# Feed-forward row blocks of later chunks transposed by DMA, and residual rows of the first stage kept on chip

## The diff under test

In stage A the residual rows are no longer loaded: there are eight row buffers, each loaded once, read by the norm and then added into and stored. A buffer is loaded again when its row block is stored. The second chunk's rows are loaded when all weights have landed; they are squared behind the first chunk's up-projection, and transposed on TensorE behind the last two down-projection groups of the first chunk. From the third chunk of A and the second chunk of C on, ScalarE issues a transposing DMA from hbf straight to hT for each row block, once the up-projection is through with hT; VectorE then multiplies hT by the norm's weight in place. Both feed-forward stages share the code; C keeps its loads.

```diff
-            self.xres = [at("xres%d" % i, [128, D], F32, 192512 + 4096 * i) for i in range(4)]
-            self.xslot = [g % 4 for g in range(NSUB)]
+            self.xres = self.xin + [at("xin%d" % (4 + i), [128, D], F32, 192512 + 4096 * i) for i in range(4)]
+            self.xin = self.xres
+            self.xslot = [g % 8 for g in range(NSUB)]
...
+    def sp_rows(self, e, last):
+
+        e.wait_ge(self.s_w2[1], 16 * 6)
+        for i in range(NCH):
+            for gl in range(4 * i + 4, min(4 * i + 8, NSUB)):
+                self.sp_load_x(e, gl)
+            if i + 1 == NCH:
+                last()
+            for gl in range(4 * i, 4 * i + 4):
+                self.sp_store(e, gl)
...
+    def by_pe(self, g):
+
+        return g < 8 or self.g0 <= g < self.g0 + 4
+
+    def turned(self, e, g):
+
+        if self.by_pe(g):
+            e.wait_ge(self.F.tp, g + 1 if g < 8 else 8 + g - self.g0 + 1)
+        else:
+            e.wait_ge(self.F.dt[g % 2], 16 * ((g - 8) // 2 + 1 if g < NSUB else 12 + (g - NSUB - 4) // 2 + 1))
...
-                elif q < 4:
-                    self.pe_transposes(e, 4 * i + 4 + q)
+                elif i == 0:
+                    for g in ((4, 5), (6, 7))[q - 6] if q >= 6 else ():
+                        self.pe_transposes(e, g)
...
+    def act_turn(self, e, g):
+
+        F, s = self.F, g % 4
+        e.wait_ge(F.hbf, g + 1)
+        e.wait_ge(F.pb, NFF * (g // 4))
+        e.dma_start_transpose(out=self.hT[:, :, s * 128:(s + 1) * 128], in_=self.hbf[g % 2][:, :]).then_inc(F.dt[g % 2], 16)
+
...
-            if self.p:
-                for s in range(4):
+            if i == 0:
+                for g in range(4, 8):
+                    self.act_norm(e, g)
+            for s in range(4):
+                if i > 0 and not self.last_chunk(i):
+                    for q in ((0, 1), (2,), (3,), ())[s]:
+                        self.act_turn(e, 4 * i + 4 + q)
+                if self.p:
                     self.act_fin(e, 4 * i + s)
...
     def dve_evac(self, e, g):
         s = g % 4
-        e.wait_ge(self.F.tp, g + 1)
-        e.tensor_tensor(out=self.hT[:, :, s * 128:(s + 1) * 128], in0=self.tp_of(g)[:, :, :],
+        h = self.hT[:, :, s * 128:(s + 1) * 128]
+        self.turned(e, g)
+        e.tensor_tensor(out=h, in0=self.tp_of(g)[:, :, :] if self.by_pe(g) else h,
                         in1=self.K.gfm[self.p][:, :].unsqueeze(2).to_broadcast([128, 8, 128]), op=ALU.mult).then_inc(self.F.hT, 1)
+
+    def dve_second(self, e, q):
+
+        if q == 5:
+            self.dve_norm(e, 4)
+            self.dve_norm(e, 5)
+        if q == 6:
+            for g in (4, 5):
+                self.dve_evac(e, g)
+                self.dve_norm(e, g + 2)
+        if q == 7:
+            self.dve_evac(e, 6)
+            self.dve_evac(e, 7)
```

More of the change, by code:

```diff
@@ L67, in __init__ @@
         self.tp, self.hT = sem("tp"), sem("hT")
+        self.dt = [sem("dt0"), sem("dt1")]
         self.pa, self.pb, self.sil, self.aT = sem("pa"), sem("pb"), sem("sil"), sem("aT")
@@ L102, in __init__ @@
             self.sil = [at("sil%d" % i, [128, 512], F32, 188416 + 2048 * i) for i in range(2)]
-            self.xres = [at("xres%d" % i, [128, D], F32, 192512 + 4096 * i) for i in range(4)]
-            self.xslot = [g % 4 for g in range(NSUB)]
+            self.xres = self.xin + [at("xin%d" % (4 + i), [128, D], F32, 192512 + 4096 * i) for i in range(4)]
+            self.xin = self.xres
+            self.xslot = [g % 8 for g in range(NSUB)]
+            self.NST = 4
         else:
@@ L118, in __init__ @@
             self.s_fg, self.s_sq2, self.s_ms2, self.s_rstd2, self.s_fin = [sem(n) for n in ("fg", "sq2", "ms2", "rstd2", "fin")]
+            self.NST = 3
         self.NX = len(self.xres)
@@ L124, in __init__ @@
         self.s_w2 = [sem("w2h0"), sem("w2h1")]
-        self.s_xin = [sem("xin%d" % i) for i in range(4)]
-        self.s_xr = [sem("xr%d" % i) for i in range(self.NX)]
-        self.s_st = [sem("st%d" % i) for i in range(self.NX)]
+        self.s_xin = [sem("xin%d" % i) for i in range(len(self.xin))]
+        self.s_xr = [sem("xr%d" % i) for i in range(self.NX)] if p else None
+        self.s_st = [sem("st%d" % i) for i in range(self.NST)]
     def banks(self, es):
@@ L175, in sp_load_x @@
         earlier = [q for q in range(gl) if self.xslot[q] == sl]
-        if earlier:
+        if self.p == 0 and gl >= 8:
+            self.sp_stored(e, gl - 8)
+        if self.p and earlier:
             e.wait_ge(self.F.hbf, self.g0 + earlier[-1] + 1)
@@ L191, in sp_store @@
             e.wait_ge(self.F.xadd, self.added(self.g0 + gl))
-        e.dma_start(out=rows(self.dst, gl), in_=self.xres[n][:, :]).then_inc(self.s_st[n], 16)
+        e.dma_start(out=rows(self.dst, gl), in_=self.xres[n][:, :]).then_inc(self.s_st[gl % self.NST], 16)
+    def sp_rows(self, e, last):
[7 more added lines that the diff above has]
+                self.sp_store(e, gl)
     def sp_body(self, e, last):
         ahead = self.NX - 1
-        if self.p == 0:
-            e.wait_ge(self.s_wg[3], 16 * 3)
         for gl in range(4, 8):
             self.sp_load_x(e, gl)
-        if self.p == 0:
-            e.wait_ge(self.s_w2[0], 16 * 6)
         for gl in range(ahead):
@@ L215, in sp_stored @@
     def sp_stored(self, e, gl):
-        e.wait_ge(self.s_st[gl % self.NX], 16 * (gl // self.NX + 1))
+        e.wait_ge(self.s_st[gl % self.NST], 16 * (gl // self.NST + 1))
     def sp_all_stored(self, e):
-        for gl in range(NSUB - self.NX, NSUB):
+        for gl in range(NSUB - self.NST, NSUB):
             self.sp_stored(e, gl)
@@ L345, in act_body @@
                 e.activation(out=self.sil[n % 2][:, :], in_=self.pa[n % 2][:, :], func=AF.Silu).then_inc(F.sil, 1)
-                if f in (12, 14, 16, 18) and not self.last_chunk(i):
+                if f in (12, 14, 16, 18) and not self.last_chunk(i) and i > 0:
                     self.act_norm(e, 4 * i + 4 + (f - 12) // 2)
-            if self.p:
-                for s in range(4):
+            if i == 0:
[6 more added lines that the diff above has]
+                if self.p:
                     self.act_fin(e, 4 * i + s)
@@ L356, in dve_norm @@
         e.wait_ge(self.F.rstd, g + 1)
-        if g >= 2:
-            e.wait_ge(self.F.tp, g - 1)
+        if g in (self.g0, self.g0 + 1):
+            if self.p:
+                e.wait_ge(self.F.dt[g % 2], 16 * 12)
+        else:
+            self.turned(e, g - 2)
         e.tensor_scalar(out=self.hbf[g % 2][:, :], in0=self.xin[self.xslot[gl]][:, :], scalar1=self.rstd[:, gl:gl + 1],
@@ L385, in dve_body @@
                                 op=ALU.mult).then_inc(F.aT, 1)
-                if f in (16, 18) and nxt:
+                if f in (16, 18) and nxt and i > 0:
                     self.dve_norm(e, 4 * i + 4 + (f - 16) // 2)
@@ L394, in dve_body @@
                 e.wait_ge(F.py, 8 * i + q + 1)
-                if h == 0:
+                if h == 0 and self.p:
                     e.wait_ge(self.s_xr[gl % self.NX], 16 * (gl // self.NX + 1))
@@ L400, in dve_body @@
                     between(q)
+                elif i == 0:
+                    self.dve_second(e, q)
                 elif q < 4:
@@ L1351, in sp_prog @@
         e.dma_start(out=K.gfm[1][:, :], in_=dr["f2g"]).then_inc(K.s_gfm[1], 16)
-        A.sp_body(e, lambda: B.sp_first(e, A))
+        A.sp_rows(e, lambda: B.sp_first(e, A))
         B.sp_body(e, A, M)
```

## What the kernel has to compute

```python
def swiglu(h, w1, w3, w2):
    return (jax.nn.silu(h @ w1) * (h @ w3)) @ w2

x = x + 0.5 * swiglu(rmsnorm(x, ffn1_norm_g[l]), ffn1_w1[l], ffn1_w3[l], ffn1_w2[l])    # stage A
x = x + hybrid_mixer(rmsnorm(x, mix_norm_g[l]), w_in[l], fox_f_bias[l], sgu_ln_g[l],    # stages B, D
                     sgu_ln_b[l], sgu_w_s[l], sgu_b_s[l], mix_out_g[l], w_out[l])
x = x + 0.5 * swiglu(rmsnorm(x, ffn2_norm_g[l]), ffn2_w1[l], ffn2_w3[l], ffn2_w2[l])    # stage C
return rmsnorm(x, final_norm_g)
# x is (8, 4096, 1024) float32, the hidden width D_FF is 2816
```

## Baseline

| what | value |
|---|---|
| median of the timed runs | 2833.05 us |
| profiled execution: its own time | 2827.26 us |
| profiled execution: span of the slowest core | 2825.7 us |
| TensorE matmuls busy | 2731.4 us, 97% |
| VectorE busy | 913.6 us, 32% |
| ScalarE busy | 1009.0 us, 36% |
| hardware DMA queue | 192.79 MB, 21.2% of 16 engines |
| software DMA queue | 39.93 MB, 9.0% of 16 engines |
| granted clock of the profiled core | 0.994 |

### Its profile

The page is one execution under the profiler, slowest core; times in us unless marked ns, Lnnn a source line. Parts: engine busy times, 40 slices in busy tenths (PEclk is TensorE's granted clock), DMA queues, the critical chain, the costliest instruction groups (busy, mean ns, idle before and its releaser), DMA issues.

```text
span 2825.7 us, 46615 instructions; the slowest of 8 cores (2817.5 to 2825.7 us)
## 1 busy us (share of the span) xinstructions
PE 2731.4 (97%) x17224; PEld 1344.4 (48%) x17224; DVE 913.6 (32%) x1415; ACT 1009.0 (36%) x1411; POOL 352.9 (12%) x533
## 2 busy tenths in 40 slices
PE   6999999999999999998899999989999999999998
PEld 2444444444444444445555555544444444444443
DVE  2222222222221478876332211122232322323322
ACT  1110211201111255545789999952112121121211
POOL 3000000000000244443110000120010000000000
PEclk9999999999999999999999999999999999999999
DMA  9822021020212643346432112378211202102011
GB/s 180 164 82 90 1 90 67 23 90 15 75 48 62 140 130 122 122 119 171 120 112 82 55 47 69 90 158 171 75 38 53 90 8 82 65 26 90 16 45 53
DMA packets 95179, 235.70 MB, mean 83 GB/s; under 512 B 10736, under 2 KB 46192, under 8 KB 94448
## 3 DMA queue, kind: packets, MB, share of 16 engines
q1 hardware_dynamic: 80720, 192.79, 21.2%
q0 software_dynamic: 14240, 39.93, 9.0%
HBM read 204.59 MB, written 68.03 MB: 96 GB/s over the span
## 4 chain that ended last, share of the span: by engine, by line
PE 81%; ACT 6%; issue 4%; DVE 3%; POOL 3%; DMA 2%; DVEq 0%; ACTq 0%; POOLq 0%; SPq 0%; another core or an unknown queue 0%
PE A_py L33 11%; PE C_py L33 11%; PE C_pb L33 11%; PE C_pa L33 11%; PE A_pa L33 10%; PE A_pb L33 10%; PE D_pS L33 6%; ACT D_PT L1237 6%; PE B_pP L33 4%; PE D_pO L33 3%; PE D_pY L33 3%; DMA A_W<-f1w 2%; POOL B_gr L622 1%; DVE D_xres L1288 1%; DVE B_yb L840 1%
## 5 line engine op out<-in xcount | busy, mean ns | idle before, releaser
L1237 ACT ACTIVATE D_PT<-D_pS 128x1024 bf16<-128x1024 f32 (+1 forms) x576 | 518.9, 950 | 59.2 <-PE D_pS L33 33.6
L345 ACT ACTIVATE A_sil<-A_pa 128x512 f32<-128x512 f32 x176 | 105.2, 598 | 772.5 <-PE A_pa L33 772.5
L33 PE MATMUL A_pa<-A_hT,A_W 128*128 128x512 bf16 x1408 | 336.0, 382 | 11.4 <-DMA A_W<-f1w 9.8
L33 PE MATMUL A_pb<-A_hT,A_W 128*128 128x512 bf16 x1408 | 333.3, 380 | 0.0
L33 PE MATMUL A_py<-A_W2h,A_aT 128*128 128x512 bf16 x1408 | 310.6, 379 | 0.1
L384 DVE TENSOR_TENSOR A_aT<-A_sil,A_pb 128x512 bf16<-128x512 f32 x176 | 121.1, 688 | 493.0 <-PE A_pb L33 493.0
L345 ACT ACTIVATE C_sil<-C_pa 128x512 f32<-128x512 f32 x176 | 104.9, 596 | 448.4 <-PE C_pa L33 448.4
L33 PEld LDWEIGHTS D_pO<-D_V,D_PT 128*128 128x128 bf16 x4224 | 201.6, 98 | 111.5 <-issue 5.6
L33 PE MATMUL C_py<-C_W2h,C_aTa 128*128 128x512 bf16 x1024 | 231.5, 379 | 0.0
L33 PE MATMUL C_pb<-C_hT,C_W13a 128*128 128x512 bf16 x960 | 226.8, 379 | 0.0
L33 PE MATMUL C_pa<-C_hT,C_W13a 128*128 128x512 bf16 x960 | 226.8, 379 | 0.0
(11 more groups left out here) (134 smaller groups left out, 2657.1 us busy)
## 6 DMA issues: line engine op xcount, KB each, us to landing
A_xin<-x SPq DMA_DIRECT2D x32, 512.0 KB, 8.9
A_xres<-x SPq DMA_DIRECT2D x32, 512.0 KB, 3.6
x1s<-A_xres SPq DMA_DIRECT2D x32, 512.0 KB, 2.6
B_xin<-x1s SPq DMA_DIRECT2D x32, 512.0 KB, 7.3
D_xres<-x1s SPq DMA_DIRECT2D x32, 512.0 KB, 3.8
x2s<-D_xres SPq DMA_DIRECT2D x32, 512.0 KB, 2.9
C_xin<-x2s SPq DMA_DIRECT2D x32, 512.0 KB, 6.4
C_xres<-x2s SPq DMA_DIRECT2D x32, 512.0 KB, 3.4
```

The source lines that it names most:

```text
L33: return e.matmul(out, lhsT=lhsT, rhs=rhs, start=first, stop=last)
L345: e.activation(out=self.sil[n % 2][:, :], in_=self.pa[n % 2][:, :], func=AF.Silu).then_inc(F.sil, 1)
L1237: e.activation(out=self.PT[n % 3][:, a0:a1], in_=self.pS[n % 2][:, a0:a1], func=AF.Exp).then_inc(self.s_P, 1)
```

## Expected

The prediction took TensorE, its matmuls following without gaps, to bound both feed-forward stages. It summed 2833 − 23 (transposes) + 11 (DMA landing) + 2 (first hand-over) = 2823 us, range 2808 to 2856.

## Timing with the edit

Run time went down by 0.93%.

The kernel takes 2805.82 us after the change (median of the timed runs). Against runs of the kernel before the ratio is 0.9907, with a 95% interval of 0.9891 to 0.9924: by the ratio 26 us less, 21 to 31. Some runs, of both kernels, were disturbed by a lower clock on one die: they are left out of the ratios, but not out of the medians.

What follows compares the result with a forecast made beforehand.

Steps and rivals of the forecast that it cites:

- Transposes leaving TensorE's queue: Both feed-forward stages: 24 and 28 row blocks no longer transposed on TensorE save 0.45 us each, 23 us in all.
- A transposing DMA takes 5 to 6 us to land: Second stage: time from handing the DMA to the queue to its landing; the excess costs some 11 us over seven chunks.
- The bound: Second stage, fourth block's hand-over: above about 4 us of landing time, group seven waits for the fifth add.
- The dropped residual loads: First stage: these loads lie beside TensorE, so dropping them gives next to nothing.
- The hand-over from the first to the second chunk: First stage: now done at the end of the first chunk's down-projection, it costs about 2 us more once.

## Afterwards

### Why the prediction was right in its main term and wrong in the time

The main cause of the measured 26 us: 52 row blocks of the two feed-forward stages, 24 in the first and 28 in the second, are no longer transposed on TensorE, which had no idle time there. Thirteen down-projections went from 39.8 to 38.0 us, 13 × 1.8 = 23.4 us. With the transposing DMAs alone the kernel before took 2811.9 us, 20 us less (16 to 24). A quicker start, 6 us, is the second cause.

- **Transposes leaving TensorE's queue shorten the run one for one, 52 × 0.45 = 23 us.** Right: 0.45 us for each block, in both stages, and the DMAs that replace them cost TensorE next to nothing.
- **A transposing DMA takes 5 to 6 us to land, and beyond about 4 us each of seven chunks of the second stage loses the excess, 11 us in all.** This is the step that failed first. The mechanism was right and the size of its term wrong: the DMA of 256 KB landed 2.8 us after its issue (median), and TensorE lost nothing in six of the seven chunks and 0.37 us at most in the other. The estimate took a 512 KB load at 3.4 us and put about 2 us on top, for which it had no row. The bound was about 1 us too tight as well: ScalarE's queue issues the DMA 0.14 us after the start of the square ahead of it, not behind its 1.06 us, so landing has about 2.9 + 2.2 = 5.1 us. The changed kernel itself shows that bound: in the fourth chunk, where landing was late, the cores under 5 us lost nothing and one at 5.39 us lost 0.37. With the fourth DMA of each chunk of the second stage done three times VectorE's scaling began 8.75 us after the hand-over, TensorE idled 3.58 us, and the kernel took 2844.18 us, 38 us above the changed one.
- **The dropped residual loads give next to nothing.** That holds: with the new handling of the rows alone only 3.7 us were gained, and the start and the hand-over told below account for that within its interval (1 to 7). But the prediction has no term for the other loads that the change moves, the second chunk's four row blocks, which now come behind all weights: it left them at nothing without a reason, and that is the second step that failed. Before, SyncE issued these 2 MB at 37 us, among the weights, and TensorE then waited for weights. Rows of the timeline of the kernel before:

```profile
37.47 1.96 SPq L178 DMA_DIRECT2D A_xin<-x  x4
```

```profile
53.69 3.57 PE L33 MATMUL A_pa<-A_hT,A_W 128*128 128x512 bf16 x8 [5.60 <-DMA A_W<-f1w]
```

  After, they are issued at 117 us on the slowest core and the first up-projection takes about 84 us, 6 less. On the slowest core of each kernel TensorE's waits for weights fell from 9.8 us to 4.4. With the second chunk's rows loaded early again, and nothing else of the change undone, it took 91 to 93 us and the kernel 2811.38.
- **The hand-over from the first to the second chunk costs about 2 us more.** Right: the first down-projection went from about 40 to 42.4 us, 2.42 of it idle time for the last two scalings on VectorE. On five of eight cores the next up-projection took 1.7 us more, at a lower clock. With the new handling of the rows alone, the quicker start and the dearer hand-over together, the kernel took 2827.23 us, 3.7 less than before.

The sum, with the measured terms: 23.4 + 6 − 2.4 = 27 us less, 25 on the five cores that also lost 1.7; measured 26. Without the 11 us that never came the prediction's sum would have been 2812 us; the 6 us of the start, which it did not have, account for the rest.

The Trainium skill, "Advanced Engine Details and Errata", section "X-Bar Transpose (TRN2)", says that transposing DMAs are as fast as regular ones. In the time to landing the two are alike here, though the transposing one has half the bytes (2.8 us for 256 KB, 2.7 us for a plain store of 512 KB). In the rate while packets run the trace differs, 180 against 312 GB/s (worked out in the last section), and the measurement decides.

### What to carry to other kernels

Work that leaves the queue of an engine without idle time is worth its full length, and its replacement may be slow as long as the work behind its landing is done before that engine needs it. Read the slack as the time between the last operation behind the landing and the group that waits for it (here 2.2 us), not from whether some engine waits: VectorE waited 3.29 us for the DMA at no cost. At the start of a kernel that streams its weights, ask of every early load whether it is needed before the weights: here 2 MB of rows that could come 80 us later cost 6 us. And a hand-over that lets TensorE idle can cost more than the idle time, through the clock that follows: here 1.7 us on top of 2.42, on five of eight cores.

### What the runs showed of the hardware

- **Idle time of TensorE was often followed by a lower clock.** In the kernel with the DMAs done three times, 3.58 us of idle time were followed by 16 matmuls in 5.14 us in place of 3.45. The granted clock by stretch (start and end, length, busy times of the five engines, then PEclk as a share of the full 2.4 GHz, DMA share, GB/s):

```profile
2216.00:2225.00 9.00, 6.61 (x31) 2.81 (x29) 1.99 (x2) 0.00 (x0) 0.30 (x1) 1.00 0.32 71
2225.00:2231.00 6.00, 4.82 (x15) 1.93 (x16) 2.82 (x4) 1.15 (x2) 0.74 (x2) 0.72 0.53 145
2231.00:2237.00 6.00, 6.00 (x30) 2.71 (x28) 0.69 (x1) 0.00 (x0) 0.00 (x0) 1.00 0.41 155
```

  0.72 is a mean over a stretch in which the clock stood at its lower level of 1.2 GHz for a part. In the changed kernel the idle 2.42 us at the end of the first chunk were followed by such a stretch on five cores (granted clock 0.67 to 0.71 from 146.2 to 151.4 us) and not on three. Nor is idle time needed: on the slowest core of the changed kernel the granted clock was 0.81 from 2111 to 2114 us, in the midst of an up-projection without a gap. What decides it stays open. That core's two stretches:

```profile
146.20:151.40 5.20, 5.13 (x16) 2.02 (x17) 0.00 (x0) 0.60 (x1) 0.00 (x0) 0.67 0.98 310
```

```profile
2111.00:2114.00 3.00, 3.00 (x13) 1.31 (x12) 0.45 (x1) 0.60 (x1) 0.00 (x0) 0.81 0.98 380
```

- **The transposing DMAs moved their bytes more slowly than the plain ones.** By the page of the profile, 13.64 MB in 2.7% of 16 engines' span of 2802.8 us are 13.64 / (0.027 × 2802.8 us) = 180 GB/s while its packets run; the plain queue's 176.01 MB in 20.1% are 312 GB/s. For 256 KB that is, as an estimate, about 1.5 us, half of the 2.8 us to landing. The packets differ too: 13.64 MB went in 54912 packets and 176.01 MB in 76112. So whether it is the transposing or the small packets that slow it is open.
- **ScalarE's queue was held 1.23 us by the issue of one transposing DMA** (the row of ScalarE's queue at 2432.80 us in the changed kernel; 1.23 is the median, 2.52 the longest), where the issues of SyncE's plain 512 KB loads and stores have medians of 0.32 to 0.44. The issue began 0.14 us after the start of a square on ScalarE and cost nothing here.
